# The state-space output norm: its weight moved into the cast, its scale onto the projected rows

## The diff under test

The products of the projection are now made from the gated values times the norm's weight, and the rms factor is applied to the projected rows of each group. Per group:

- the gate is applied to the first token tile inside the scan loop and to the second tile in the offset step;
- the high part is a ScalarE activation that multiplies by the norm's weight as it casts, and the low part is one VectorE instruction that multiplies and subtracts;
- the squares are made on ScalarE, and their sums are 32 products of one column each, with the squares as stationary operand, so that the sums lie token by token; GpSimd takes the power of -1/2;
- each group is projected into its own set of banks (4 to 7 and 0 to 3 in turn), and VectorE adds the banks times the factor to the residual, which ScalarE has multiplied by ALPHA ahead of the scan loop.

The split of the first weight piece moves ahead of the scan loop (ScalarE) and into it (VectorE). The last two pieces, instead of three, are projected for the first token tile ahead of the second.

```diff
@@ -371,8 +371,8 @@
         zT = take(NX, SEQ)
         er = take(2, 512)
         yo = take(2, 512)
-        ysq = xbcT[:, NX:NXBC, :].rearrange("p (a b) t -> p a (b t)", a=2)
-        yrn = er.rearrange("p a b -> p (a b)").rearrange("p (g t) -> p g t", g=SG)
+        ysq = [raw[:, RAW - 1, 0:1024], raw[:, RAW - 1, 1024:2048]] + [
+            xbcT[:, NX + SG * i:NX + SG * i + SG, :].rearrange("p k t -> p (k t)") for i in range(2)]
 
         def y_lo(k):
 
@@ -389,6 +389,15 @@
         nacs = take(TT, SH)
         sdd = take(SH)
         sdec = take(SH)
+        ymean = take(TT * SG)
+        yrn = take(TT * SG)
+
+        def y_bank(g):
+            return 4 - 4 * (g % 2)
+
+        def out_c(n):
+
+            return (n - N2) % CUT
 
         def bc(ap, n):
 
@@ -417,7 +426,7 @@
                 pieces0[n + half] = cols(w_in0, at, width)[:, 4 * half:4 * half + 4, :]
 
         out_units = [(rows(w_out0, 4 * i, 4), 2 + i) for i in range(2)]
-        loaded = [sem(f"slot{i}_loaded") for i in range(RING)]
+        loaded = {i: sem(f"slot{i}_loaded") for _, i in out_units}
         raw_loaded = [sem(f"raw{i}_loaded") for i in range(RAW)]
         lo_made = sem("lo_made")
         piece_used = sem("piece_used")
@@ -609,8 +618,10 @@
                 for t in range(TT):
                     pool.wait_ge(sem("ln_var"), TT * n + t + 1)
                     pool.tensor_tensor(rstd[:, t:t + 1], mv[:, t, 1:2], nhalf[:, t:t + 1], ALU.pow).then_inc(sem("ln_rstd"), 1)
-                if n == 1 and limit > 2:
+                if n == 1 and limit > 3:
                     join(2)
+                    pool.wait_ge(sem("y_mean"), 1)
+                    pool.tensor_tensor(yrn[:, :], ymean[:, :], nhalf[:, 0:1].to_broadcast([P, TT * SG]), ALU.pow).then_inc(sem("y_rn"), 1)
 
 
         @block.scalar
@@ -807,6 +818,9 @@
             for g in range(SG):
                 act.wait_ge(sem("state_made"), g + 1)
                 act.copy(state[:, 512 * g:512 * g + 512], ps[:, 4 + g, :]).then_inc(sem("state_copied"), 1)
+            dense_high(N2, N2 % RAW_D, out_c(N2), N2 // RAW_D + 1)
+            act.wait_ge(sem("x_turned"), 4 * 3)
+            act.activation(x_tok[:, :, :], x_tok[:, :, :], ACT.Copy, scale=ALPHA)
             for i in range(TT * SG):
                 t, g = i // SG, i % SG
                 act.wait_ge(sem("acs_rows"), i + 1)
@@ -816,28 +830,36 @@
                     h = 8 * g + r
                     act.activation(seg[:, i % 2, r, :], ps[:, 2 * (i % 2) + r // 4, (r % 4) * P:(r % 4 + 1) * P], ACT.Exp,
                                    bias=nacs[:, t, h:h + 1]).then_inc(sem("seg_made"), 1)
-            for q in range(4):
+            def offset_decay(q):
                 act.wait_ge(sem("yoff_made"), q + 1)
                 if q >= 2:
                     act.wait_ge(sem("yoff_added"), q - 1)
                 act.activation(er[:, q % 2, :], ps[:, 1 + 2 * (q % 2), :], ACT.Exp).then_inc(sem("er_made"), 1)
-            dense_high(N2, N2 % RAW_D, N2 % CUT, N2 // RAW_D + 1)
-            act.wait_ge(sem("yoff_added"), 4)
+
+            def y_high(g):
+                act.wait_ge(sem("y_gated"), g + 1)
+                for j in range(4 * g, 4 * g + 4):
+                    last = act.activation(y_hi[:, j, :], xbcT[:, j, :], ACT.Copy, scale=ssm_nw(j))
+                last.then_inc(sem("y_hi_made"), 1)
+
+            def out_high(n):
+                dense_high(n, n % RAW_D, out_c(n), n // RAW_D + 1)
+
+            offset_decay(0)
+            offset_decay(1)
+            y_high(0)
+            offset_decay(2)
+            y_high(1)
+            out_high(N2 + 1)
+            offset_decay(3)
+            y_high(2)
+            y_high(3)
             for g in range(SG):
-                act.wait_ge(sem("y_ss"), g + 1)
-                act.activation(yrn[:, g, :], ps[:, 4 + g, 0:SEQ], ACT.Ln, bias=eps_rms[:, 0:1], scale=1.0 / (SI // SG)
-                               ).then_inc(sem("norm_ln"), 1)
-            for g in range(SG):
-                act.wait_ge(sem("norm_ln"), 4 + g + 1)
-                act.activation(yrn[:, g, :], yrn[:, g, :], ACT.Exp, scale=-0.5).then_inc(sem("y_rn"), 1)
-            for g in range(SG):
-                act.wait_ge(sem("y_full"), g + 1)
-                act.copy(y_hi[:, 4 * g:4 * g + 4, :], xbcT[:, 4 * g:4 * g + 4, :]).then_inc(sem("y_hi_made"), 1)
-                if g < CUT - 1:
-                    n = N2 + g + 1
-                    dense_high(n, n % RAW_D, n % CUT, n // RAW_D + 1)
+                act.activation(ysq[g], xbcT[:, 4 * g:4 * g + 4, :].rearrange("p k t -> p (k t)"), ACT.Square).then_inc(sem("ysq_made"), 1)
+                if g == 0:
+                    out_high(N2 + 2)
             for n in range(N2 + CUT, NPRE):
-                dense_high(n, n % RAW_D, n % CUT, n // RAW_D + 1)
+                out_high(n)
             def cut_high(n, it, odd):
                 i = n % RAW
                 act.wait_ge(raw_loaded[i], count(16 * (PPE // RAW), it, (16 * (n // RAW + 1) + raw_before(i))))
@@ -995,7 +1017,9 @@
                 for t in range(TT):
                     xt = x[:, t, :]
                     dve.wait_ge(*ready[t])
-                    if add:
+                    if n == 2:
+                        link(group_add(SG - 1, t))
+                    elif add:
                         halves = xt.rearrange("p (b n) -> p b n", b=2)
                         link(STT(halves, halves, ALPHA, ps[:, 4 + 2 * t:6 + 2 * t, :], ALU.mult, ALU.add))
                     dve.bn_stats(stats[:, t, 0, :], xt[:, 0:512])
@@ -1314,9 +1338,19 @@
                     yj = xbcT[:, j, t * P:(t + 1) * P]
                     last = STT(yj, yj, dcol[:, j:j + 1], ps[:, 4 + i % 2, c * P:(c + 1) * P], ALU.mult, ALU.add)
                 last.then_inc(sem("y_added"), 1)
-
+                if t == 0:
+                    dve.wait_ge(sem("y_added"), i + 1)
+                    dve.wait_ge(sem("z_silu"), NX // 2)
+                    gated(g, 0)
+
+            def gated(g, t):
+                yg = xbcT[:, 4 * g:4 * g + 4, t * P:(t + 1) * P]
+                link(TTO(yg, yg, zT[:, 4 * g:4 * g + 4, t * P:(t + 1) * P], ALU.mult))
 
             for i in range(TT * SG):
+                if i == 2:
+                    dve.wait_ge(sem("state_made"), SG)
+                    dense_low(N2, N2 % RAW_D, out_c(N2))
                 dve.wait_ge(sem("seg_made"), 8 * (i + 1))
                 dve.wait_ge(sem("cb_copied"), TT)
                 if i >= 2:
@@ -1327,35 +1361,59 @@
             y_diag(TT * SG - 1)
             dve.wait_ge(sem("y_added"), TT * SG)
 
-            for q in range(4):
+            def offset_add(q):
                 dve.wait_ge(sem("er_made"), q + 1)
                 link(TTO(yo[:, q % 2, :], er[:, q % 2, :], ps[:, 2 * (q % 2), :], ALU.mult))
                 yq = xbcT[:, 4 * q:4 * q + 4, P:2 * P]
                 TTO(yq, yq, four(yo[:, q % 2, :]), ALU.add).then_inc(sem("yoff_added"), 1)
-
-            dve.wait_ge(sem("yoff_added"), 4)
-            dve.wait_ge(sem("z_silu"), NX // 2)
-            for g in range(SG):
-                yg = xbcT[:, 4 * g:4 * g + 4, :]
-                link(TTO(yg, yg, zT[:, 4 * g:4 * g + 4, :], ALU.mult))
-                if g >= 2:
-                    dve.wait_ge(sem("y_ss"), g - 1)
-                TTO(ysq[:, g % 2, :].rearrange("p (k t) -> p k t", k=4), yg, yg, ALU.mult).then_inc(sem("ysq_made"), 1)
-            dense_low(N2, N2 % RAW_D, N2 % CUT)
-            for g in range(SG):
-                dve.wait_ge(sem("y_rn"), g + 1)
+                dve.wait_ge(sem("yoff_added"), q + 1)
+                yq = xbcT[:, 4 * q:4 * q + 4, P:2 * P]
+                TTO(yq, yq, zT[:, 4 * q:4 * q + 4, P:2 * P], ALU.mult).then_inc(sem("y_gated"), 1)
+
+            def y_low(g):
+                dve.wait_ge(sem("y_hi_made"), g + 1)
                 for j in range(4 * g, 4 * g + 4):
-                    last = STT(xbcT[:, j, :], xbcT[:, j, :], ssm_nw(j), yrn[:, g, :], ALU.mult, ALU.mult)
-                last.then_inc(sem("y_full"), 1)
-            for g in range(SG):
-                ks = slice(4 * g, 4 * g + 4)
-                dve.wait_ge(sem("y_hi_made"), g + 1)
-                TTO(y_lo(ks), xbcT[:, ks, :], y_hi[:, ks, :].bitcast(F32), ALU.subtract).then_inc(sem("y_ready"), 1)
-                if g < CUT - 1:
-                    n = N2 + g + 1
-                    dense_low(n, n % RAW_D, n % CUT)
+                    last = STT(y_lo(j), xbcT[:, j, :], ssm_nw(j), y_hi[:, j, :].bitcast(F32), ALU.mult, ALU.subtract)
+                last.then_inc(sem("y_ready"), 1)
+
+            def out_low(n):
+                dense_low(n, n % RAW_D, out_c(n))
+
+            def group_add(g, t):
+                xt = x_tok[:, t, :].rearrange("p (b n) -> p b n", b=2)
+                b = y_bank(g) + 2 * t
+                return STT(xt, ps[:, b:b + 2, :], yrn[:, SG * t + g:SG * t + g + 1], xt, ALU.mult, ALU.add)
+
+            offset_add(0)
+            offset_add(1)
+            y_low(0)
```

(75 more changed lines are left out.)

## The computation

```python
def rms_norm(x, w):
    xf = x.astype(jnp.float32)
    return xf * lax.rsqrt(jnp.mean(jnp.square(xf), axis=-1, keepdims=True) + RMS_EPS) * w

def mamba2_mixer(x, w_in, conv_w, conv_b, dt_bias, a_log, d_skip, norm_w, w_out):
...
    y = ssd_chunked(xs, dt, -jnp.exp(a_log.astype(f32)),
                    bmat.reshape(Bsz, T, SSM_GROUPS, SSM_STATE), cmat.reshape(Bsz, T, SSM_GROUPS, SSM_STATE))
    y = y + d_skip.astype(f32)[:, None] * xs.astype(f32)
    y = y.reshape(Bsz, T, SSM_D_INNER) * jax.nn.silu(z.astype(f32))
    y = rms_norm(y.reshape(Bsz, T, SSM_GROUPS, -1), norm_w.reshape(SSM_GROUPS, -1)).reshape(Bsz, T, SSM_D_INNER)
    return y.astype(x.dtype) @ w_out
...
x = layer_norm(DEEPNORM_ALPHA * x + mix, ln_g[i, 0], ln_b[i, 0])
```

## Where the time went without the edit

| | |
|---|---|
| time, median of 3 runs | 1732.63 us (1732.62 to 1737.77) |
| the profiled execution's own time | 1732.0 us |
| its span in the trace | 1730.2 us |
| TensorE (PE) busy | 1618.2 us, 94% |
| VectorE (DVE) busy | 1293.6 us, 75% |
| ScalarE (ACT) busy | 966.6 us, 56% |
| GpSimd (POOL) busy | 34.6 us, 2% |
| chain that ended last, by engine | PE 85%, DVE 9%, ACT 3% |
| cast of a weight piece on ScalarE, L640, mean | 1877 ns |
| subtraction for its low part on VectorE, L989, mean | 2261 ns |

### One profiled run, no edit

How to read it: one execution, slowest core, us unless ns; L and a number is a source line. 1 busy time by engine, 2 the same in 40 slices (tenths; PEclk the granted TensorE clock), 3 DMA queues, 4 the chain that set the end, 5 groups by cost and what they waited for, 6 DMA issues and landing times.

```text
span 1730.2 us, 22455 instructions
## 1 busy us (share of the span) xinstructions
PE 1618.2 (94%) x8767; PEld 1381.5 (80%) x8768; DVE 1293.6 (75%) x1080; ACT 966.6 (56%) x819; POOL 34.6 (2%) x34
## 2 busy tenths in 40 slices
PE   7978989998999869799999999999999999999995
PEld 6868579997999648788888888888888888888884
DVE  4756355555667574698898888898998988998995
ACT  3323144442344542477777776776776777777772
POOL 3000000000100000000000000000000000000000
PEclk9988989999899989699999999999999999999997
DMA  9240155554454013699999999999999999999990
GB/s 323 80 139 1 49 168 174 192 185 155 146 171 147 1 30 121 234 370 360 363 359 361 347 368 351 348 356 356 363 360 335 361 370 335 371 362 345 367 342 26
DMA packets 210751, 441.04 MB, mean 255 GB/s; under 512 B 7172, under 2 KB 57568, under 8 KB 210656
## 3 DMA queue, kind: packets, MB, share of 16 engines
q1 hardware_dynamic: 208656, 434.42, 70.2%
q10 hardware_dynamic: 1440, 4.78, 0.8%
q0 software_dynamic: 560, 0.48, 0.1%
HBM read 438.61 MB, written 1.05 MB: 254 GB/s over the span
## 4 chain that ended last, share of the span: by engine, by line
PE 85%; DVE 9%; ACT 3%; issue 1%; POOL 0%; DMA 0%; POOLq 0%; ACTq 0%; DVEq 0%
PE ps L1997 18%; PE ps L1999 18%; PE ps L1998 18%; PE ps L1556 4%; PE ps L1557 4%; PE ps L1558 4%; DVE w_lo L989 2%; PE ps L1549 2%; DVE arena L1016 2%; PE ps L1992 1%; PE ps L2022 1%; ACT w_hi L640 1%; PE ps L1815 1%; PE ps L1816 1%; PE ps L1817 1%
## 5 line engine op out<-in xcount | busy, mean ns | idle before, releaser
L1364 DVE TENSOR_TENSOR w_lo<-raw,w_hi 128x2048 fp32r<-128x2048 f32 x252 | 577.4, 2291 | 90.7 <-ACT w_hi L845 86.5
L845 ACT CAST w_hi<-raw 128x2048 fp32r<-128x2048 f32 x252 | 482.8, 1916 | 174.7 <-PE ps L1999 160.3
L1997 PE MATMUL ps<-w_hi,xg_hi 128*128 128x512 f32 x672 | 269.3, 401 | 4.7 <-DVE xg_lo L1421 3.2
L1999 PE MATMUL ps<-w_hi,xg_lo 128*128 128x512 f32 x672 | 263.4, 392 | 0.0
L989 DVE TENSOR_TENSOR w_lo<-raw,w_hi 128x2048 fp32r<-128x2048 f32 (+1 forms) x73 | 164.5, 2261 | 132.1 <-ACT w_hi L640 132.0
L1998 PE MATMUL ps<-w_lo,xg_hi 128*128 128x512 f32 x672 | 262.7, 391 | 0.0
L1556 PE MATMUL ps<-xT_hi,w_hi 128*128 128x256 f32 x768 | 221.0, 288 | 12.9 <-DVE w_lo L989 7.7
L1557 PE MATMUL ps<-xT_lo,w_hi 128*128 128x256 f32 x768 | 220.2, 287 | 0.0
L1558 PE MATMUL ps<-xT_hi,w_lo 128*128 128x256 f32 x768 | 220.0, 286 | 0.0
L1364 DVE TENSOR_TENSOR xT_lo<-raw,xT_hi 128x2048 fp32r<-128x2048 f32 x84 | 192.4, 2290 | 31.6 <-ACT xT_hi L845 31.1
L640 ACT CAST w_hi<-raw 128x2048 fp32r<-128x2048 f32 (+1 forms) x73 | 136.3, 1877 | 141.9 <-PE ps L1558 95.3
(11 more groups left out here) (363 smaller groups left out, 2255.4 us busy)
## 6 DMA issues: line engine op xcount, KB each, us to landing
raw<-in_moe_w_gate SPq DMA_DIRECT2D x112, 1024.0 KB, 5.8
raw<-in_moe_w_up SPq DMA_DIRECT2D x112, 1024.0 KB, 6.6
raw<-in_moe_w_down SPq DMA_DIRECT2D x112, 1024.0 KB, 6.1
raw<-in_ssm_w_in SPq DMA_DIRECT2D x20, 1024.0 KB, 5.3
raw<-in_ffn_w_gate SPq DMA_DIRECT2D x11, 1024.0 KB, 5.4
raw<-in_ffn_w_up SPq DMA_DIRECT2D x11, 1024.0 KB, 5.3
raw<-in_ffn_w_down SPq DMA_DIRECT2D x11, 1024.0 KB, 4.9
raw<-in_even_w_in SPq DMA_DIRECT2D x10, 1024.0 KB, 14.2
```

The costliest lines, as they stand in the source:

```text
L845: act.copy(e_hi((n + 2 * odd) % CUT_E), raw[:, i, :]).then_inc(sem("hi_made"), 1)
L1364: TTO(e_lo(c), raw[:, n % RAW, :], e_hi(c).bitcast(F32), ALU.subtract).then_inc(lo_made, 1)
L1997: mm(out_ap, hi, whi, start=start, stop=False)
L1999: return mm(out_ap, lo, whi, start=False, stop=stop)
```

## Forecast, written ahead of the run

Bound by a chain across engines, not any engine's total: 24 - 2.8 - 2 - 7.4 - 0.6 is about 11 us gained, plus up to 2 from the projection's slow start; 1720.5 us expected, between 1714 and 1727.

## Timing with the edit

New time over old: 0.9979, so close to no change.

| | before | after |
|---|---|---|
| median | 1732.1 us (20 executions, 1727.28 to 2085.51) | 1726.62 us (20 executions, 1724.38 to 1736.2) |
| ratio, with its 95% interval | | 0.9979 (0.9970 to 0.9989) |
| traced execution, its own time and span | 1732.0, 1730.2 us | 1725.76, 1723.9 us |
| PE, DVE, ACT, POOL busy | 1618.2, 1293.6, 966.6, 34.6 us | 1623.1, 1292.0, 968.1, 38.2 us |
| PE, DVE, ACT on the chain | 85%, 9%, 3% | 85%, 9%, 3% |

A forecast was written before the change was run, and what follows sets the result against it.

The forecast's parts named there:

- The projection's first product moves up to the end of the offset products: Between offset products and projection: the norm leaves the chain, so projection starts when the offsets end, freeing up to 24 us.
- The loop starts 2.2 us later: Head of the scan loop: ScalarE's added weight cast and residual scaling, 1.9 us each, delay the loop some 2.2 us.
- VectorE's early work adds 0.6: Scan loop: VectorE's early subtraction and gating add about 0.6 us to the loop's delay.
- 2 us of waiting for the second weight piece: Projection: the second weight piece is split behind the last offsets and second group, costing 2 us of waiting.
- The one-column sums take 7 us at full clock, and 0.4 for the mean: TensorE's queue in the projection: 32 one-column products cost about 7 us at full clock, the mean 0.4.
- its way to lose: Sums and projection: clock falls to half, sums take 14 us, half the products add 19; about 1746 us, slower 0.05.
- The projection's slow start may go: Start of the projection: its slow first products may disappear, worth up to 2 us.
- The residual additions fit beside TensorE: Projection: residual additions of three groups, 1.23 us each half, run beside TensorE's work.
- the last norm starts about 0.6 us late: Behind the projection: the last norm begins about 0.6 us late, with two pieces left behind the first token tile.
- The offset products keep their 12.6 us: Offset products on TensorE, ahead of the projection: the forecast's sum has no term for a change in their time.

## Looking back

### Why the prediction came out wrong in size

The direction was right, and the size was not: 12 us forecast, 3.6 us by the ratio (0.9979, 0.9970 to 0.9989). That is a change within 0.3%, to which the forecast gave a chance of 0.09. The median, 1726.62 us, lies just inside the upper end of the range given, 1727; the mean, 1728.0 us, does not, so that the median falls inside says little for the forecast.

**The main cause of the outcome.** The norm left the chain between the offset products and the projection. The projection now starts when the offset products end, where 24.06 us lay between them. Most of that was paid back: 3.68 us in a longer scan loop, 1.81 us in a wait for the second weight piece, 9.96 us for the sums of squares (32 one-column products) and the mean in TensorE's queue, 1.76 us for projection products at half clock, 0.59 us for a late layer norm. With 0.06 from the offset products 6.3 us are left in an execution whose offset products run at full clock. In a second traced execution of the same kernel those products ran at half clock, took 21.13 us instead of 12.64, and nothing was left in this stage (-0.1 us).

The first trace is 5.7 us short of the 12 forecast: 2.6 in the sums and the mean (9.96 against 7.4), 2.6 in the projection's own products (1.76 slower, where almost 1 us of gain had been counted in), 0.9 in the loop (3.68 against 2.8); small items give 0.3 back. The way from 6.3 down to 3.6 us is what executions with slow offset products lose, if the eight of 20 at 1728 us or more are of that kind.

Step by step:

- *The projection's first product moves up to the end of the offset products, worth up to 24 us.* Right: it starts at 624.45 us, the end of the offset products, with no wait.
- *The loop starts 2.2 us later, and VectorE's early work adds 0.6.* Too small, 3.68 measured. The later start was about right, 1.9 us; left out was the clock. The late exponentials left TensorE idle for 3.18 us, and its next products ran at half clock (1.71 us for 16 instead of 1.09). VectorE was on time: it still waited 1.16 us for ScalarE behind the early subtraction. With the cast, the residual's scaling and the subtraction moved behind the loop together it took 30.60 us instead of 34.04.
- *2 us of waiting for the second weight piece.* Right, 1.81; but the half clock behind the wait was left out. The piece took 7.34 us. With its split made earlier there was no wait, and the first two pieces together took 11.11 us instead of 14.77: 1.81 less for the wait, 1.85 for the clock.
- *The one-column sums take 7 us at full clock, and 0.4 for the mean.* **This is the step that failed most.** They took 9.72 us and 0.24. They begin at the forecast pace (1.84 us for 16 instructions); then the granted clock falls in them, although TensorE is busy for 9.71 of the 9.72 us, and the projection products behind them start at 0.43 us instead of 0.23. With sums of 128 equal columns in the same number of products they took 7.16 us at a clock of 1.00, and the six pieces behind them 33.21 us instead of 35.16. The forecast named a fall of the clock here as its way to lose, with the sums at 14 us and half of the projection's 192 products at half clock, and left it out of the sum; it came in the smaller size of 9.72 us and about nine products.
- *The projection's slow start may go, worth up to 2 us.* Wrong: it came back in two places, and the 192 products took 47.88 us instead of 46.12.
- *The residual additions fit beside TensorE, and the last norm starts about 0.6 us late.* Right: the last addition starts 0.63 us after the end of the projection, where it started 0.04 us after it.
- *The offset products keep their 12.6 us.* Taken for granted, and wrong in part of the executions. Eight of 20 took 1728 us or more at a mean clock of 0.954 to 0.959; the one of this kind that was traced, a further execution of 1730.9 us at 0.954, shows the 21.13 us.

Shown is that the sums cost what they cost: with all but one of them left out the projection ended 11.55 us sooner after its start. Shown is also where one execution of the second kind loses its time. Not shown is what lets the clock fall in the offset products, in which TensorE never rests. A wait of 2.25 to 2.31 us ends 1.0 us ahead of them, and the fall comes within their first 0.9 us in the four traces that have it (of this kernel and three variants); but in five traces, that of the kernel before among them, the same wait was followed by full clock. A kernel with the loop's head work moved behind the loop had the fall in one traced execution as well, so the long wait at the loop's head is not needed. How often it comes can only be guessed from the times and mean clocks: 11 of 12 executions were slower at 0.953 to 0.958 with the second piece early, 8 of 20 at 0.954 to 0.959 in the changed kernel, 1 of 10 at 0.959 in the two kernels with the head work moved. No run tells why, and they were not all taken on one chip. The kernel before was traced once, with the offset products at 1.00. Its 25 executions taken beside the variants have mean clocks of 0.960 to 0.965, none under the 0.960 of the traced one, so nothing points to the fall there.

The Trainium skill, "TensorE: Matmul & The Clock Gate", section "What's actually happening", says that the clock goes to half or full by how busy the array has been, and by a window that runs free of the kernel, so that one kernel shows different stretches from run to run. The traces agree for the waits of 3.18 and 1.81 us (half clock soon behind each), and for the difference between executions: behind the same wait of 2.25 to 2.31 us the clock fell in some and held in others. The sums fell to half where the profile counts TensorE as busy throughout (9.71 of 9.72 us), and the offset products stayed at half through unbroken work (21.13 of 21.13 us), so busy time as the profile counts it does not tell the clock.

### What to carry to other kernels

When work is taken off the chain into TensorE's queue, cost it with the clock that it leaves behind: a run of one-column products took 2.56 us longer than the same products 128 columns wide, and what followed 1.95 us longer. Look at the granted clock of each stretch, not at the busy share, and at the spread of the executions before trusting one trace: here one kernel's two traces gave, in the stage that was changed, a gain of 6.3 us and none. An early start for work that is not urgent is not free where a short chain is about to begin: two ScalarE instructions and one of VectorE together cost 3.4 us at the head of the loop, and nothing behind it.

### What the runs showed of the hardware

- A product in fp32 with one moving column takes as long as one with 128: 16 instructions 1.84 and 1.95 us at full clock, about 0.11 us from one to the next. The Trainium skill, "TensorE: Matmul & The Clock Gate", section "LDWEIGHTS (loading the stationary operand)", says that a weight load's time goes by the stationary columns; its formula gives about 107 ns for 128 columns, an estimate from that page of the skill, and the trace has 112 from one instruction to the next (7.16 us by 64). No run here changes the stationary columns, so that the weight load sets this pace is not shown.
- In each of the six traces with one-column sums (two of this kernel, four of variants) their clock fell, in the third of four blocks of 16 instructions (2.64 to 3.18 us for that block), with or without a wait ahead; with 128 columns it did not.
- Once at half clock, the offset products stayed there to their end, 20 us of work without a pause; the projection products behind them came back to full clock (the two weight pieces after them took 12.70 us at a mean clock of 0.87).
- GpSimd's power of -1/2 took 3.63 us for 8 values in each partition, and 1.51 us for one. It is beside the path here, since VectorE splits two pieces meanwhile:

```profile
649.21 3.63 POOL L624 TENSOR_TENSOR arena<-arena,nhalf 128x8 f32<-128x8 f32 x1 [204.02 <-DVE arena L1398]
681.91 1.51 POOL L620 TENSOR_TENSOR rstd<-mv,nhalf 128x1 f32<-128x1 f32 x1 [29.07 <-DVE mv L1028]
```
